# Slot gates from row sums, places from their sign, and masks and router weights loaded in another order

**Trace summary.** The page is one execution under the profiler, slowest core; times in us unless marked ns, Lnnn a source line. Parts: engine busy times, 40 slices in busy tenths (PEclk is TensorE's granted clock), DMA queues, the critical chain, the costliest instruction groups (busy, mean ns, idle before and its releaser), DMA issues.

```text
span 894.3 us, 10136 instructions
## 1 busy us (share of the span) xinstructions
PE 813.6 (91%) x4245; PEld 443.6 (50%) x4245; DVE 334.6 (37%) x643; ACT 204.5 (23%) x392; POOL 62.2 (7%) x89
## 2 busy tenths in 40 slices
PE   2699999999997898899999999976899999999992
PEld 0477777567565673545344443434454444444431
DVE  2354228488217734413233222334612323133223
ACT  3124216133115633211111111101311111111111
POOL 3100000000407302100000000000000000000000
PEclk9899999999997999699999999999999999999996
DMA  9977755626949227999999999999239999999941
GB/s 353 413 291 299 290 214 196 264 84 227 284 129 205 16 95 279 428 432 425 427 429 425 430 424 429 427 416 409 101 150 424 428 427 428 427 427 428 427 194 71
DMA packets 35281, 283.30 MB, mean 317 GB/s; under 512 B 3310, under 2 KB 4390, under 8 KB 16800
## 3 DMA queue, kind: packets, MB, share of 16 engines
q1 hardware_dynamic: 32896, 277.88, 75.3%
q0 software_dynamic: 2112, 4.16, 4.0%
q10 hardware_dynamic: 224, 0.57, 0.2%
HBM read 281.53 MB, written 1.05 MB: 316 GB/s over the span
## 4 chain that ended last, share of the span: by engine, by line
PE 77%; DVE 11%; DMA 5%; ACT 3%; issue 3%; POOL 1%; DVEq 0%; ACTq 0%; SPq 0%
PE bank L883 25%; PE bank L907 13%; PE bank L872 7%; PE bank L647 3%; PE bank L644 3%; PE bank L619 3%; PE bank L620 3%; PE bank L621 3%; PE bank L561 3%; DMA sb_ring<-in_w_mod 3%; DVE sb_moe_arena L1600 2%; PE bank L920 1%; DMA sb_moe_arena<-in_b_router 1%; DVE sb_mixer_arena L1417 1%; PE bank L733 1%
## 5 line engine op out<-in xcount | busy, mean ns | idle before, releaser
L883 PE MATMUL bank<-sb_ring_b,sb_moe_arena 128*64 128x512 f32 x512 | 141.3, 594 | 0.0
L883 PE MATMUL bank<-sb_ring,sb_moe_arena 128*64 128x512 f32 x512 | 141.2, 594 | 0.0
L883 PEld LDWEIGHTS bank<-sb_ring,sb_moe_arena 128*64 128x64 f32 x512 | 44.7, 137 | 67.8 <-issue 67.7
L883 PEld LDWEIGHTS bank<-sb_ring_b,sb_moe_arena 128*64 128x64 f32 x512 | 44.5, 137 | 67.4 <-issue 67.0
L907 PE MATMUL bank<-sb_ring,sb_moe_arena 128*64 128x512 f32 x256 | 70.8, 595 | 1.6 <-ACT sb_moe_arena L1243 1.6
L907 PE MATMUL bank<-sb_ring_b,sb_moe_arena 128*64 128x512 f32 x256 | 70.8, 595 | 0.0
L872 PEld LDWEIGHTS bank<-sb_moe_arena 128*128 128x128 f32 x512 | 62.9, 204 | 15.6 <-issue 15.6
L872 PE MATMUL bank<-sb_moe_arena 128*128 128x128 f32 x512 | 65.9, 291 | 4.1 <-DVE sb_moe_arena L1678 4.1
L561 PE MATMUL bank<-sb_ring,sb_small 128*32 128x512 f32 x384 | 48.8, 634 | 14.3 <-DMA sb_ring<-in_w_mod 14.2
L1204 ACT ACTIVATE sb_moe_arena<-bank,sb_mod2T 128x128 f32<-128x128 f32 (+1 forms) x72 | 27.9, 468 | 143.8 <-PE bank L872 138.4
L1689 DVE TENSOR_TENSOR sb_moe_arena<-sb_moe_arena,bank 128x512 f32<-128x512 f32 x16 | 16.8, 1052 | 114.1 <-PE bank L883 114.1
(11 more groups left out here) (232 smaller groups left out, 1004.9 us busy)
## 6 DMA issues: line engine op xcount, KB each, us to landing
sb_ring<-in_w_mod SPq DMA_DIRECT2D x24, 2048.0 KB, 12.6
sb_ring_b<-in_w_gate SPq DMA_DIRECT2D x16, 2048.0 KB, 16.0
sb_ring_b<-in_w_up SPq DMA_DIRECT2D x16, 2048.0 KB, 18.8
sb_ring<-in_w_down SPq DMA_DIRECT2D x16, 2048.0 KB, 22.9
sb_ring<-in_w_gate SPq DMA_DIRECT2D x16, 2048.0 KB, 17.5
sb_ring_b<-in_w_down SPq DMA_DIRECT2D x16, 2048.0 KB, 19.5
sb_ring<-in_w_up SPq DMA_DIRECT2D x16, 2048.0 KB, 19.7
sb_ring<-in_w_in SPq DMA_DIRECT2D x8, 2048.0 KB, 17.4
```

The source lines that it names most:

```text
L883: last = mm(bank[64 * e:64 * e + 64, :], xT[:, k, 64 * e:64 * e + 64], w[e][:, k * F:(k + 1) * F], start=k == 0, stop=k == KC - 1, tile_po ...
```

**Timings so far.**

- median of 3 runs: 895.33 us
- the profiled execution's own time: 896.22 us
- its span: 894.3 us
- mean granted TensorE clock: 0.968 of full
- PE busy: 813.6 us (91%)
- DVE busy: 334.6 us (37%)
- ACT busy: 204.5 us (23%)
- POOL busy: 62.2 us (7%)
- chain that ended last: PE 77%, DVE 11%, DMA 5%, ACT 3%, issue 3%, POOL 1%
- HBM traffic: 281.53 MB read, 316 GB/s over the span

**Computes.**

```python
def grouped_moe(u, w_router, b_router, w_gate, w_up, w_down):
    s = jax.nn.sigmoid(jnp.einsum('bld,de->ble', u, w_router).astype(jnp.float32))
    sb = s + b_router.astype(jnp.float32)
    ...
    w_sel = w_sel / jnp.sum(w_sel, axis=-1, keepdims=True)
    gates = jnp.sum(jax.nn.one_hot(idx, N_EXPERTS, dtype=jnp.float32) * w_sel[..., None], axis=-2).astype(u.dtype)
    y = jnp.zeros_like(u)
    for e in range(N_EXPERTS):
        h = jax.nn.silu(u @ w_gate[e]) * (u @ w_up[e])
        y = y + gates[..., e:e + 1] * (h @ w_down[e])
    return y
```

**Modification.** The one-hot places Pm are multiplied by the gates into Pg. Pg instead of Pm is transposed; ScalarE copies the result with a row sum, which is the slot's gate, and takes its sign, which is the transposed one-hot matrix. The last scatter product takes bank 6 and waits for the copy of the hidden rows. GpSimd loads and masks eight biases at once, and loads the router's weights and bias before attention. Two clock-keeping products are added in layer 0, one in layer 1. Buffers move accordingly.

```diff
-SCAT_BANKS = (0, 1, 7, 0)
+SCAT_BANKS = (0, 1, 7, 6)
...
-                    keep_clock(7, 3)
+                    keep_clock(7, 5)
                 else:
-                    keep_clock(7, 5)
+                    keep_clock(7, 6)
...
             def places_T(sems, n):
+                pe.wait_ge(sems["p_ready"], n * 2 + 2)
                 for tt in range(NT):
-                    tr(psum[7][:, tt * P:(tt + 1) * P], Pm[:, tt, :], ident)
-                for tt in range(NT):
-                    last = mm(psum[7][:, NT * P:NT * P + 2], Pm[:, tt, :], pair_gates[:, tt, :], start=tt == 0,
-                              stop=tt == NT - 1)
+                    last = tr(psum[7][:, tt * P:(tt + 1) * P], Pg[:, tt, :], ident)
                 last.then_inc(sems["PT_ps"], 1)
...
-            def scatter(sems, n, buf):
+            def scatter(sems, n, buf, taken_T):
...
                     if i == 3:
-                        pe.wait_ge(sems["sc_add"], n * 4 + 1)
+                        pe.wait_ge(sems["hT"], taken_T)
...
             def places_out(sems, n, buf):
                 act.wait_ge(sems["PT_ps"], n + 1)
-                A(PT[buf], psum[7][:, 0:NT * P], ACT.Copy)
-                for e in range(2):
-                    last = A(slot_gate[buf][64 * e:64 * e + 64, :], psum[7][64 * e:64 * e + 64, NT * P + e:NT * P + e + 1],
-                             ACT.Copy)
-                last.then_inc(sems["PT"], 1)
+                A(PTg, psum[7][:, 0:NT * P], ACT.Copy, accum_out=slot_gate[buf])
+                A(PT[buf], psum[7][:, 0:NT * P], ACT.Sign).then_inc(sems["PT"], 1)
...
                 V.tensor_tensor(Pm.rearrange("p t (e s) -> p t e s", e=2), iota, of_pair(rk),
-                                ALU.is_equal)
-                V.tensor_copy(pair_gates, of_pair(gts)[:, :, :, 0]).then_inc(sems["p_ready"], 1)
+                                ALU.is_equal).then_inc(sems["p_ready"], 1)
+                dve.wait_ge(sems["p_ready"], n * 2 + 1)
+                V.tensor_tensor(Pg.rearrange("p t (e s) -> p t e s", e=2), Pm.rearrange("p t (e s) -> p t e s", e=2),
+                                of_pair(gts), ALU.mult).then_inc(sems["p_ready"], 1)
...
             pool.wait_ge(gram, len(LEVELS))
-            for i in range(4):
+            for i in range(N_BIAS):
                 load_bias(i)
-            for i in range(BH * NT):
-                pool.wait_ge(b_dma[i % N_BIAS], 32 * (i // N_BIAS + 1))
-                Gp.tensor_tensor(bias[i % N_BIAS], bias[i % N_BIAS], cst[:, C_COLM:C_COLM + T],
-                                 ALU.add).then_inc(b_ready, 1)
-                if i == 2:
-                    for tt in range(NT):
-                        power(ro_ready, tt + 1, rstdo[:, tt * H:(tt + 1) * H], ssq[:, tt * H:(tt + 1) * H], ro_rstd)
-                if i + 4 < BH * NT:
-                    if i + 4 >= N_BIAS:
-                        pool.wait_ge(sc_max, i + 5 - N_BIAS)
-                    load_bias(i + 4)
+            for i in range(N_BIAS):
+                mask_bias(i)
+            pool.wait_ge(gram, NLEV)
+            for twice in range(2):
+                pool.dma_start(wr[:, :, 16 * twice:16 * twice + 16],
+                               w_router.rearrange("(p k) e -> p k e", p=P)).then_inc(s_rt, 16)
+            pool.dma_start(brt, b_router.rearrange("(a e) -> a e", a=1).to_broadcast([P, 16])).then_inc(s_rt, 16)
+            readout_power(0)
+            for i in range(N_BIAS, BH * NT):
+                pool.wait_ge(sc_max, i + 1 - N_BIAS)
+                load_bias(i)
+                if i == N_BIAS + 1:
+                    readout_power(1)
+                if i > N_BIAS:
+                    mask_bias(i - 1)
+            mask_bias(BH * NT - 1)
...
-            pool.wait_ge(y_done, 2 * NT)
-            for twice in range(2):
-                pool.dma_start(wr[:, :, 16 * twice:16 * twice + 16],
-                               w_router.rearrange("(p k) e -> p k e", p=P)).then_inc(s_rt, 16)
-            pool.dma_start(brt, b_router.rearrange("(a e) -> a e", a=1).to_broadcast([P, 16])).then_inc(s_rt, 16)
```

More of the change, by code:

```diff
@@ L290, in build @@
         Pm = area(18, [NT, P], M)
-        pair_gates = area(19, [NT, 2], M)
+        Pg = area(34, [NT, P], M)
+        PTg = area(35, [NT * P], M)
         slot_gate = [area(19.25 + 0.25 * n, [1], M) for n in range(2)]
@@ L298, in build @@
         rs = area(30, [3 * KB], M)
-        wr = area(33, [KC, 32], M)
-        brt = area(34, [16], M)
-        logT = area(34.25, [T], M)
+        wr = area(36, [KC, 32], M)
+        brt = area(37, [16], M)
+        logT = area(33, [T], M)
         MB = area(37.25, [4, D], M)
@@ L375, in count_skipped @@
             for n in BY[name]:
-                eng.sem_inc(OVER[n], MORE * PAIRS * {"sc_ps": 4, "sc_add": 4, "xg_ps": 2, "yg": 2}.get(n, 1))
+                eng.sem_inc(OVER[n], MORE * PAIRS * {"sc_ps": 4, "sc_add": 4, "xg_ps": 2, "yg": 2, "p_ready": 2}.get(n, 1))
         def chunks(w):
@@ L868, in gather @@
             def gather(sems, n):
-                pe.wait_ge(sems["p_ready"], n + 1)
+                pe.wait_ge(sems["p_ready"], n * 2 + 1)
                 for k in range(KC):
@@ L947, in experts @@
                         pe.wait_ge(s["PT"], n + 1)
-                        scatter(s, n - 1, (n - 1) % 2)
+                        scatter(s, n - 1, (n - 1) % 2, n + 1)
                     down(s, n, landed_pair(n, "d"))
                 pe.wait_ge(s["sc_add"], 4 * (end - 1))
-                scatter(s, end - 1, (end - 1) % 2)
+                scatter(s, end - 1, (end - 1) % 2, end)
                 return go
@@ L968, in overflow_pair @@
                 down(s, n, weights("d"))
-                scatter(s, n, 0)
+                scatter(s, n, 0, n + 1)
             def moe(l):
@@ L1839, in load_bias, with mask_bias @@
                                    src).then_inc(b_dma[i % N_BIAS], 16)
-            pool.wait_ge(gram, len(LEVELS))
-            for i in range(4):
-                load_bias(i)
-            for i in range(BH * NT):
+            def mask_bias(i):
                 pool.wait_ge(b_dma[i % N_BIAS], 32 * (i // N_BIAS + 1))
@@ L1847, in _, with readout_power @@
                                  ALU.add).then_inc(b_ready, 1)
-                if i == 2:
-                    for tt in range(NT):
-                        power(ro_ready, tt + 1, rstdo[:, tt * H:(tt + 1) * H], ssq[:, tt * H:(tt + 1) * H], ro_rstd)
-                if i + 4 < BH * NT:
-                    if i + 4 >= N_BIAS:
-                        pool.wait_ge(sc_max, i + 5 - N_BIAS)
-                    load_bias(i + 4)
+            def readout_power(tt):
+                power(ro_ready, tt + 1, rstdo[:, tt * H:(tt + 1) * H], ssq[:, tt * H:(tt + 1) * H], ro_rstd)
+            pool.wait_ge(gram, len(LEVELS))
+            for i in range(N_BIAS):
[10 more added lines that the diff above has]
+                pool.wait_ge(sc_max, i + 1 - N_BIAS)
+                load_bias(i)
+                if i == N_BIAS + 1:
[3 more added lines that the diff above has]
+            mask_bias(BH * NT - 1)
             def load_columns(n):
```

**Outcome.** The edit saved 1.2% of the run time.

| | before | after |
|---|---|---|
| median | 895.86 us (4 runs, 895.09 to 896.81) | 886.38 us (4 runs, 885.05 to 887.12) |
| ratio | | 0.9884, 95% interval 0.9866 to 0.9902 |
| the profiled execution's own time | 896.22 us | 886.6 us |
| its span | 894.3 us | 884.7 us |
| mean granted TensorE clock | 0.968 | 0.973 |

A forecast was written before the change was run, and what follows sets the result against it. The weight stream was taken to bound layer 0, while layer 1's pair savings fit in full. Attention 1.5, layer 0 5.5 and layer 1 5.5 sum to 12.5 us, about 883 us; predicted 883.5 us, range 880 to 888.5.

The forecast's parts named there:

- Layer 1's experts: Second layer's expert pairs: 0.7 us of PE saved a pair, 5.5 us in all, which fit before its last down weights.
- The weight stream caps layer 0: First layer: PE is close to the weight stream, so only 5.5 us of the 10 that PE saves count.
- the router's bias: First layer's routing: PE's 3.5 us wait for the bias goes when it is loaded during attention, -3.4 us.
- the DVE step: First layer's routing: DVE's 1.25 us step beside POOL's scaling comes earlier and should shrink, -1 us.
- the pairs: Every expert pair: gate matmuls go (0.4 us), last scatter product stops waiting (0.35 us); 5.5 us a layer.
- The size of the cap: First layer: 4 us of lead of the last down weights plus 1.5 us of DMA time from the router's load, 5.5 us.
- In routing the forecast: First layer's routing: two added clock-keeping matmuls harmless if the granted clock stays up; at half clock about 3 us.
- Attention: Attention: masks no longer queued behind POOL's power; DVE's 1.2 us wait goes, -1.5 us with what follows.
- The slower rival: Half clock through routing, no stream gain, Sign's table reloads 0.6 us a pair beyond savings: about 900 us; slower: 0.02.

**Why the prediction was right, and which step missed.**

The kernel went from 895.9 to 886.4 us, a ratio of 0.9884 (0.9866 to 0.9902); 883.5 us had been predicted, within 880 to 888.5. The main cause, outright: layer 1's experts became 5.8 us faster because PE's own work bounds them, and layer 0's only as much as the stream of expert weights allowed, 3.1 us of some 13 that PE had saved there; 2.3 us came from attention, and 1.7 us were lost between the layers in the profiled execution, where PE ran at half clock for longer. The numbers by stage are those of one profiled execution of each kernel.

- **Layer 1's experts: predicted -5.5 us, measured -5.8.** The gate products cost 0.34 us a pair and the last scatter product's wait 0.5 us, 0.84 in all, over the 7 pairs ahead of the last up product (the forecast had 0.7 us a pair over all 8). With these two put back in layer 1 alone its experts took 208.80 us instead of 203.04, exactly as before the change, and the kernel 891.1 us. Leaving 2,048 KB out of that layer's loads changed nothing (886.8 against 886.4 us).
- **The weight stream caps layer 0: right, and it is the step that mattered.** A reader of the chain of waits would have added 3.5 us for the router's bias, 1 us for the DVE step, 3 us of half clock in the first gather and 5.5 us for the pairs. With the gate products and the scatter product's wait put back in layer 0 alone the kernel took 887.4 us against 886.4, and 0.2 us more in the profile. Loading the router's weights ahead, with nothing else changed but the places of a few buffers, was worth 1.5 us (ratio 0.9986, 0.9965 to 1.0007) where the chain showed 3.5 to 7.5. Leaving out the load of 2,048 KB in layer 0 gave 4.7 us (881.7 us). What PE saves in this layer was forecast as 10 us and was some 13: the first gather, 6.76 us at half clock and 3.81 at full, stood in no term. Under the cap it made no difference to the end.
- **The size of the cap was the step that missed.** The prediction gave layer 0 5.5 us: 4 us by which the last down weights were ahead of PE, and 1.5 us of stream freed by moving the router's loads. The first term was read from the wrong weights and from a median of two slices: the second down slice landed at 588.6 us and was taken at 590.6, 2.0 us ahead. The last up weights were the tightest: their second slice landed at 578.6 us and was taken at 579.6, 1.0 us ahead. The second term is 2.2 us (the landing moved from 235.9 to 233.8 us after the first issue). Together 3.2 us, and the last up product did move by 3.1.
- **The clock after the waits was left out of the sum.** In routing the forecast held: with the gap gone the granted clock stayed at full (2.4 GHz) through the added clock-keeping products, ten of which took 4.56 us. But PE now stands idle for 2.38 us ahead of layer 0's last up product, which then ran 8.66 us instead of 7.09, at half clock (1.2 GHz) in its first 3 us, and the first pooling product took 7.82 us instead of 7.25. This is what the profiled execution shows. How often it happens is open: the stretch between the layers (layer 0's last up product to layer 1's first gather) was 70.9 to 71.1 us in three of the seven profiles with the router's loads moved ahead and 67.5 to 69.4 us in the other four.
- **Attention: predicted -1.5 us, measured -2.3.** With the old order of masks and powers put back in the changed kernel, attention's first products to the first expert weights took 75.89 us again, against 73.55 (the kernel took 888.8 us). The 1.2 us that DVE waited for a mask are half of it. Rows of the kernel before also show a small DVE operation of 1.23 us beside POOL's work that takes 0.29 us elsewhere; how the rest divides was not tested.
- **The slower rival did not happen.** It wanted half clock through routing and reloads of ScalarE's function table for Sign in every pair; routing ran at full clock, and ScalarE's rows show no reload inside the pairs.
- **The total.** The forecast's terms add up to 12.5 us, which from 895.33 us is 882.8 and not the 883.5 that was given; nothing is said of the 0.7 us. Against the profile's 9.6 us, layer 0 fell short by 2.4 us and the clock cost 1.7, while attention and layer 1 gave 1.1 us more. So part of the closeness of the total is luck: two misses of opposite sign.

The terms as measured, -2.3, -3.1, +1.7, -5.8 and -0.2 us, add up to the 9.6 us between the two profiles (9.5 us between the medians).

The interleaving of small loads with the stream is what the Trainium skill, "DMA: Bandwidth & Descriptors", section "Issuing engines are not separate DMA queues", states: transfers end up on the same 16 DMA engines whichever engine started them. The trace agrees: with the router's loads, issued by POOL, moved out of the stretch and nothing else changed, SP's last up weights of layer 0 landed 2.5 us earlier (2.2 us in the changed kernel). The Trainium skill, "DMA: Bandwidth & Descriptors", section "Specifications", puts the smallest transfer for full rate at 512 bytes. The router's rows are written in pieces of 64 bytes, and the trace agrees in direction: the loads were 0.14 MB, 0.3 us at 427 GB/s by an estimate, and cost some seven times that; over 6 us while they were under way the DMA engines moved 364 GB/s instead of 438. No run here changed the size of the pieces, so that it is their size which costs is not shown.

**What to carry to other kernels.**

When loads run without a gap, compare landing with use for every slice, the last of each group and each kind of weight: the smallest lead is all that PE may gain before it waits. A wait that heads the chain is worth no more than that lead and what the stream itself gains (here 3.4 us in the layer, 1.5 us at the end by the median), if a full stream sets the end; test by putting the saved work back in one stage, or by leaving bytes out of one stage, and read which of them moves the end. Once PE is ahead of its loads, the next microsecond is in the bytes, or in small transfers that share the stream, and not in PE's instructions.

**What the runs showed that was not expected.**

- A wait for weights does not always bring the half clock. Ahead of the last up product of layer 0, PE had a wait of 2.38 us in the changed kernel and 2.37 us in the one that has the gate products and the scatter product's wait back in layer 1; the first then took 8.66 us and the second 7.09. The kernel before with the router's loads alone moved ahead waited 2.03 us with 7.09 us after it, the one with that work back in layer 0 2.04 us with 8.62. So the length of the wait alone does not decide it. The stretch between the layers varies by 3.6 us (67.5 to 71.1 us) for this and for the first pooling product, which took 5.57 to 7.90 us. The row of the kernel with the work back in layer 1:

```profile
576.72 7.09 PE L890 MATMUL bank<-sb_ring,sb_moe_arena 128*64 128x512 f32 x32 [2.37 <-DMA sb_ring<-in_w_up]
```

- What lies ahead of attention differs by up to 3.2 us between profiles of kernels that are alike up to there. Over 33 executions the kernel before ranged from 892.5 to 899.1 us, so differences below 2 us are better read from a stretch than from a median.
- A lead can be used up quickly: in the changed kernel layer 1's last up weights land at 847.6 us and are taken at 848.2. So by these landing times layer 1 would be bound by its stream too after another 0.6 us off PE there; this was not tried.
